# Unread products of constants in TensorE's waits of a decoder-trunk kernel

### Which function is being tuned?

```python
h = jnp.concatenate([mix, xo], axis=-1) @ w_out[i]
x = layer_norm(ALPHA * x + h, ln1_g[i], ln1_b[i])
if i % 2 == 0:
    f = swiglu(x, ffn_w_gu[j], ffn_w_down[j])                  # dense, 1024 -> 2 x 3584 -> 1024
else:
    f = moe_swiglu(x, moe_router[j], moe_w_gu[j], moe_w_down[j])
x = layer_norm(ALPHA * x + f, ln2_g[i], ln2_b[i])
...
def moe_swiglu(x, w_router, w_gu, w_down):
    logits = jnp.einsum('btd,de->bte', x, w_router)
    top_val, top_idx = lax.top_k(logits, TOP_K)
    gates = jax.nn.softmax(top_val, axis=-1)
    ...
    for e in range(N_EXP):
        y = y + combine[..., e:e + 1] * swiglu(x, w_gu[e], w_down[e])
```

### What does the change do?

A new helper, `unread(o, n)`, issues n products of `ones` with the first 128 columns of `ones` into a bank that the next named product is about to overwrite; nobody reads them and no semaphore tells of them. It is called nine times: 4 ahead of each mean, 6 ahead of each variance (both norms that go through `norm`), 12 ahead of `mem_columns(1)`, 12 ahead of the dense layer, 17 ahead of the router, 8 ahead of `rank` and 3 ahead of `first`; 72 products, 144 instructions of MATMUL. The wait for the bank now stands ahead of these products, the other waits stay with the product that had them.

```diff
+            def unread(o, n):
+                for _ in range(n):
+                    mm(o[:, 0:P], ones, ones, True, True)
+
             def norm(lay, which, count):
+                o = bank("ln_mean", lay, which)
+                unread(o, 4)
                 pe.wait_ge(sig("res_ready"), count)
-                full(mm(bank("ln_mean", lay, which)[:, 0:NT], ones, mu, True, True), "ln_mean", lay, which)
-                full(variance(bank("ln_var", lay, which), KT, LN_PARTS[lay, which]), "ln_var", lay, which)
+                full(mm(o[:, 0:NT], ones, mu, True, True), "ln_mean", lay, which)
+                o = bank("ln_var", lay, which)
+                unread(o, 6)
+                full(variance(o, KT, LN_PARTS[lay, which]), "ln_var", lay, which)
 
             w_out(0)
             norm(0, 0, 1)
+            unread(bank("mem", 1, 0), 12)
             mem_columns(1)
+            unread(bank("gate", 0, 0), 12)
...
             pe.wait_ge(sig("router_landed"), 16)
             o = bank("logT")
+            unread(o, 17)
             for k in range(KT):
...
+            o = bank("rank")
+            unread(o, 8)
             pe.wait_ge(sig("sel_ready"), 1)
-            o = bank("rank")
...
+            unread(bank("first", 0), 3)
             pe.wait_ge(sig("rows_ready"), 1)
             pe.wait_ge(sig("sel0_ready"), 1)
```

### Where does the old version spend its time?

The page is one execution under the profiler, slowest core; times in us unless marked ns, Lnnn a source line. Parts: engine busy times, 40 slices in busy tenths (PEclk is TensorE's granted clock), DMA queues, the critical chain, the costliest instruction groups (busy, mean ns, idle before and its releaser), DMA issues.

```text
span 1729.1 us, 21209 instructions
## 1 busy us (share of the span) xinstructions
PE 1664.1 (96%) x8744; PEld 1393.9 (81%) x8745; DVE 1238.5 (72%) x1170; ACT 951.1 (55%) x836; POOL 88.2 (5%) x105
## 2 busy tenths in 40 slices
PE   7999889799999999899999999999999999999996
PEld 4688877799999778668888888888888888888874
DVE  2447664655666412458888988888888889888897
ACT  0345122333333233247777777777777777777774
POOL 3100410000000100010000000000000000000200
PEclk9999999999999999889999999999999999999998
DMA  6723102788883723539999999999999999999992
GB/s 231 232 97 137 62 22 71 258 275 313 290 240 126 239 75 123 182 139 391 379 368 394 384 376 390 364 387 391 368 395 375 370 394 379 381 391 366 380 394 92
DMA packets 217462, 484.99 MB, mean 280 GB/s; under 512 B 7606, under 2 KB 38475, under 8 KB 217315
## 3 DMA queue, kind: packets, MB, share of 16 engines
q1 hardware_dynamic: 205648, 439.99, 69.8%
q0 software_dynamic: 10880, 41.36, 7.0%
q10 hardware_dynamic: 830, 2.21, 0.4%
HBM read 452.43 MB, written 31.24 MB: 280 GB/s over the span
## 4 chain that ended last, share of the span: by engine, by line
PE 92%; DVE 4%; issue 1%; ACT 1%; DMA 1%; DVEq 0%; POOL 0%; SPq 0%; ACTq 0%
PE ps L2002 89%; PE ps L1999 4%; DVE sb L1304 1%; DVE split_w L1304 1%; ACT split_w L1183 0%; DMA out_s_state_conv<-sb 0%; DMA sb<-in_x_sample 0%; DVE sb L1905 0%; DVE sb L1983 0%; DVE sb L1689 0%; DVE sb L1977 0%; DVE sb L1896 0%; ACT sb L1092 0%; DVE sb L1325 0%; ACT sb L1033 0%
## 5 line engine op out<-in xcount | busy, mean ns | idle before, releaser
L1304 DVE TENSOR_TENSOR split_w<-half_slots,split_w 128x2048 fp32r<-128x2048 f32 x330 | 753.2, 2290 | 176.7 <-ACT split_w L1183 98.3
L1183 ACT ACTIVATE split_w<-half_slots 128x2048 fp32r<-128x2048 f32 x288 | 552.8, 1920 | 170.0 <-PE ps L2002 169.7
L2002 PE MATMUL ps<-split_w,split_xe 128*128 128x512 f32 x2688 | 635.7, 393 | 0.8 <-DVE split_xe L1304 0.7
L2002 PEld LDWEIGHTS ps<-split_w,split_xe 128*128 128x128 f32 x2688 | 501.3, 188 | 104.9 <-DVE split_w L1304 1.1
L2002 PE MATMUL ps<-sb 128*128 128x264 f32 (+8 forms) x1976 | 412.0, 368 | 26.3 <-DVE sb L1304 5.7
L2002 PEld LDWEIGHTS ps<-sb 128*128 128x128 f32 (+4 forms) x1976 | 315.3, 189 | 113.6 <-issue 50.6
L2002 PE MATMUL ps<-split_w,split_he 128*128 128x512 f32 x1344 | 315.2, 390 | 1.0 <-DVE split_he L1304 1.0
L2002 PEld LDWEIGHTS ps<-split_w,split_he 128*128 128x128 f32 x1344 | 251.5, 188 | 54.0 <-DVE split_he L1304 2.2
L2002 PE MATMUL ps<-x_hi,split_w 128*128 128x264 f32 x896 | 164.2, 285 | 3.1 <-DVE x_lo L1304 3.1
L2002 PEld LDWEIGHTS ps<-x_hi,split_w 128*128 128x128 f32 x896 | 139.6, 190 | 3.3 <-issue 3.3
L1100 ACT ACTIVATE split_w<-half_slots 128x2048 fp32r<-128x2048 f32 x42 | 80.3, 1913 | 93.8 <-PE ps L2002 93.8
(11 more groups left out here) (241 smaller groups left out, 634.4 us busy)
## 6 DMA issues: line engine op xcount, KB each, us to landing
half_slots<-in_moe_w_gu SPq DMA_DIRECT2D x184, 1024.0 KB, 7.5
half_slots<-in_moe_w_down SPq DMA_DIRECT2D x104, 1024.0 KB, 8.2
late_half<-in_moe_w_gu SPq DMA_DIRECT2D x40, 1024.0 KB, 8.0
half_slots<-in_ffn_w_gu SPq DMA_DIRECT2D x28, 1024.0 KB, 7.2
half_slots<-in_ffn_w_down SPq DMA_DIRECT2D x14, 1024.0 KB, 5.8
sb<-in_a_w_in SPq DMA_DIRECT2D x6, 2048.0 KB, 8.2
sb<-in_w_out SPq DMA_DIRECT2D x4, 2048.0 KB, 7.9
x_sent_rows<-sb POOLq DMA_DIRECT2D x4, 2048.0 KB, 11.8
```

What stands on the lines that cost most here:

```text
L1183: act.activation(split_w[:, off % SPLITS, 0, :], halves[half], ACT.Copy).then_inc(sig("unit_hi"), 1)
L1304: return dve.tensor_tensor(o, x0, x1, op)
L2002: return pe.matmul(o, l, r, start=start, stop=stop)
```

### How fast was the old version?

| | us |
|---|---|
| median of 3 runs | 1731.64 (1729.32 to 1734.67) |
| the profiled execution, own time | 1730.96 |
| its span, first to last instruction | 1729.1 |
| first norm to the dense layer's first product | 312.6 to 328.1 |
| dense layer | 328.1 to 574.2 |
| norm of layer 1 to the first expert's first product | 718.3 to 758.0 |
| experts | 758.0 to 1712 |

### What did the forecast say?

TensorE, 92% of the chain that ended last, was taken as the bound, slowed by half-clock stretches after waits. Gains 1.6 + 3.0 + 2.45 + 2.4 less 0.3 cost made 9.15 us: forecast 1722.2 us, range 1718 to 1727.5.

### Did it help?

New time over old: 0.9943, so faster.

The changed kernel takes 1722.47 us, the median of 4 runs (1720.11 to 1722.56), against 1731.48 us for the kernel before (1729.32 to 1734.67): a ratio of 0.9943, 95% interval 0.9929 to 0.9957. In two later series of six runs its median was 1722.40 and 1723.70 us. The profiled execution took 1720.11 us, its span is 1718.3 us.

A forecast was written before the change was run, and what follows sets the result against it.

The forecast's parts named there:

- The gain is the half-clock work behind the waits: TensorE's work after idle waits runs at half clock; filling the waits removes these falls, 9.15 us in all after costs.
- The cost of the groups: At the nine filled waits: restarts behind unread products, nothing at best, 2 us at worst; 0.3 us taken.
- Dense layer, 1.6 us: Start of the dense layer: 3.4 us at half clock would run at full clock, gaining 1.6 us.
- Variance, 3.0 us: Variance in layer 1's norm: its 16 instructions would take 3.80 us instead of 6.80, gaining 3.0.
- Router, 2.45 us: Router of layer 1: its 16 instructions would take 3.80 us instead of 6.25, gaining 2.45.
- rival in which falls move: Clock still falls ahead of the router or in the routing; only dense layer and variance gain: 1726.7 us, chance 0.08.
- Routing and first expert, 2.4 of at most 4.8: `rank` 1.4, `first` 1.7 and the experts' start 1.7 us: 4.8 if all falls go; half, 2.4, taken.
- The sum: Over the whole kernel: 1.6 + 3.0 + 2.45 + 2.4 - 0.3 = 9.15 us gained.
- Constants do hold the clock: Rival claimed the opposite: products of ones run at half in layer 1's norm and overrun their waits: 1738 us, chance 0.05.
- transposes too: Rival: transposes do not count for the clock; falls at dense layer and routing next to them stay: 1725.8 us, chance 0.07.
- The experts were not bound by weights: Rival claimed the opposite: experts bound by weights, so only part of the gain ahead of them stays: about 1730, chance 0.03.

The follow-up runs named there:

- six-row run: The changed kernel with all 72 unread products using six rows of contraction instead of 128: 1738.31 us, ratio 1.0032 to the kernel before.
- doubled groups: The changed kernel with every group of unread products twice as long: 1734.35 us, ratio 1.0004 to the kernel before.
- layer 0 alone: The changed kernel without the unread products of layer 1, keeping those of the first norm and dense layer: 1729.49 us, ratio 0.9984 to the kernel before.
- layer 1 alone: The changed kernel without the unread products of layer 0, keeping those of layer 1: 1726.57 us, ratio 0.9969 to the kernel before.
- without the 17: The changed kernel without the 17 unread products ahead of the router, in two series: 1723.64 and 1722.21 us, ratios 0.9949 and 0.9927 to the kernel before.

### Why was the prediction right, point by point?

- **The gain is the half-clock work behind the waits.** Right, by the sum above and by the six-row run, where the same waits are filled and nothing is won.
- **The cost of the groups** was taken as 0.3 us in all. Right in substance: the doubled groups cost what their overruns come to, so single groups lie inside their waits, and in the first norm, at an unchanged clock, ten of them cost nothing (7.13 and 7.06 us). No row stands behind the restarts of up to 0.2 us, and none was measured. The margins were put at 0.1 to 0.3 us and measured 0.4 to 0.5 at the four long waits, because 0.122 us per instruction took the drain of a row's last one into account for all; the changed kernel's rows of 24 and 16 instructions, 2.84 and 1.95 us, differ by 0.11 an instruction.
- **Dense layer, 1.6 us.** 1.6 in the profile. The medians of layer 0 alone give 2.9, whose interval (0.7 to 4.7) holds 1.6; that some executions have two falls there, as its expectation has it, is shown by no profile: before, layer 1 alone and six rows have one each.
- **Variance, 3.0 us.** From the residual to ScalarE's use of it 10.13 before, 7.06 after: 3.07.
- **Router, 2.45 us.** 6.25 to 3.83: 2.42. But the step counted it as won for good, and without the 17 the stretch to the experts is only 0.7 to 1.0 us longer and the median the same: part of what is avoided there comes later, in the routing. This is a part of the rival in which falls move, which had 0.08.
- **Routing and first expert, 2.4 of at most 4.8.** This term was too large: 6.87 less 3.07 and 2.42 leaves 1.4, most of it `rank` at the full clock. `first` took about what it did and the experts still begin at half; both falls stayed in all three profiles of the changed kernel.
- **The sum** of the measured terms is 8.5 us, 9.15 was forecast, and the medians moved by 9.0. The routing was 1.0 too large and the cost 0.3 too large, which partly cancel; that the forecast, 1722.2, lies within 0.3 us of the measured 1722.47 is luck beyond that, as the changed kernel's own median moved to 1723.70 in a later series.
- **The rivals.** Constants do hold the clock here, transposes too. The experts were not bound by weights: from their first product to the end it is 971.1 us before and 971.2 after.

### What carries over to other kernels?

Where a slow stretch of TensorE follows its wait, look at the granted clock in windows behind each wait before looking for another cause, and price each fall by the work that runs at half, not by the wait. Filling a wait with work that nobody reads cost nothing here up to the length of the wait and its full price beyond it, so take the length from the trace; and try the filler out, since a busy engine is not all that counts (products of 128 rows and transposes won 9 us here, products of six rows lost 6). Judge such a change by the stage and by span times clock: single executions differ by as much as the change brings, stages with the same falls only by 0.1 us or so, and a fall that is avoided in one place can turn up in the next.

### What did the runs show of the hardware that was not expected?

- With products of six rows of contraction in the waits the clock fell while TensorE was busy for 6.55 of 6.70 us. The router's products, which have 128 rows of contraction and only 8 rows of result, ran at 1.00 throughout in the changed kernel (3.70 of 3.70 us busy).
- With fp32 transposes of a constant in the waits the clock was full for 23.2 us, and the kernel as fast as with products (1722.93 against 1722.47 us).
- The scatter between executions of one program, 10 us in some series, is for the most part how much of them runs at half: the profiled executions of 1717.09 and 1727.67 us of one kernel differ by 10.6 us in span and by 1.9 in span times clock.
